# Key-latent rows loaded and split together with the k_a columns, first loads issued from two engines, output summed in two banks

### Which function is being tuned?

```python
u = rms_norm(x, g_in) @ w_in            # x: 512 x 1024
(q_a, k_a, v_a, q_idx, k_idx, w_idx, z_a, c_q, c_kv, k_rope, z_b, q_m, z_m) = split(u)
# A: 6 heads, keys chosen by an indexer
score = sum_h w_idx[h] * relu(q_idx[h] . k_idx)     # 8 index heads of 64
keep  = top_k(score where chunk(key) <= chunk(query), 128)
y_a   = softmax(norm(q_a) norm(k_a)^T / 8 - slope * |distance|, kept keys) @ v_a
# B: 6 heads, low-rank latents (c_q 256, c_kv 128), shared rotary key of 32
q, kv = norm(c_q) @ w_uq, norm(c_kv) @ w_ukv
y_b   = softmax(norm/rope(q) norm/rope([k_nope, k_rope])^T * 96**-0.5, chunk-causal) @ v
# M: 4 heads over 256 memory tokens
y_m   = softmax(norm(q_m) norm(norm(mem) @ w_mk)^T / 8) @ (norm(mem) @ w_mv)
out   = x + concat(y_a * silu(z_a), y_b * silu(z_b), y_m * silu(z_m)) @ w_out
```

### Which lines change?

- The load order holds `row.k` (the whole row block of `w0`: 128 key-latent columns, 32 of `k_rope`, 64 of `k_idx`) and `ka.k` (384 columns of `k_a`), both into the slot of chunk 8+k. Before, the key-latent columns and the other 96 were two loads into two places. `ka.0` and the first gains are issued from ScalarE ahead of its table load; the rest of the gains comes later.
- ScalarE and the subtracting engine split 608 columns of a chunk at once; before, 128 and 480 apart. All subtractions of chunks 8 to 15 are on GpSimd; before, all were on VectorE.
- The matmuls of the projections have the same sizes; `p.k.0` reads the first 128 columns of the joint slot.
- The output projection sums its two pieces of 256 columns in banks 6 and 7, with matmuls of 256 columns in place of 512. The lower half is stored from SyncE, the upper half from ScalarE.
- The doubled index key gets a tile of its own, filled by two copies; the mask is loaded early; the lists of all engines are redrawn (only their beginnings, and of two the ends, are shown).

```diff
@@ -33,7 +33,8 @@
-ROUNDS = [KVL, 512 + 264 + A_W + ROPE + HD, A_W + M_W + A_W, A_W + B_W + M_W, 2 * M_W, DM]
+KA_W = ROPE + HD + A_W
+ROUNDS = [KVL, 512 + 264 + KVL + KA_W, A_W + M_W + A_W, A_W + B_W + M_W, 2 * M_W, DM]
 KEY_LATENT, KEYS_A, VALUES_A, GATES, MEM, OUT = range(6)
@@ -43,9 +44,9 @@
     VALUES_A: [["qam"], [("va", 0), ("va", 1)], [("va", 2), ("va", 3)]],
     GATES: [["z"]],
     MEM: [[("mem", 0)], [("mem", 1)]],
-    OUT: [["out"]],
+    OUT: [[("out", 0), ("out", 1)]],
 }
-ACC_BANK = {"ckv": 2, "q_idx": 7, "qam": 7, "z": 6, ("mem", 0): 3, ("mem", 1): 4, "out": 6,
+ACC_BANK = {"ckv": 2, "q_idx": 7, "qam": 7, "z": 6, ("mem", 0): 3, ("mem", 1): 4, ("out", 0): 6, ("out", 1): 7,
             **{("ka", t): 3 + t for t in range(NT)}, **{("va", t): 3 + t for t in range(NT)}}
 O_BANKS = {"B": 7, "A": 3, "M": 4}
 T_BANKS = {"B": (2,), "A": (5, 2), "M": (5, 2)}
@@ -56,10 +57,9 @@
 W_WIDTH = max(ROUNDS)
 OWN_COLS = {KEYS_A: Q_IDX_W + IH + QL, VALUES_A: A_W + M_W, GATES: A_W + B_W + M_W, MEM: 0, OUT: DM}
-SPLIT = (KEY_LATENT, KEYS_A, VALUES_A, MEM)
+SPLIT = (KEYS_A, VALUES_A, MEM)
 OWN_HALF = 392
-KA_W = A_W + ROPE + HD
-N_RAW, N_HI, HI_WIDTH = 8, 4, 512
+N_RAW, N_HI, HI_WIDTH = 8, 4, KVL + KA_W
 WARM_UP = (512, 512, 128)
@@ -84,50 +84,49 @@
     LOADS: """
-        x.0 weights.0 weights.1 weights.8 weights.9 x.1 own.0 x_own.0 weights.10 weights.2 weights.11 x.2 x.3 x.4
-        keys_own.0 weights.3 keys_own.1 keys_own.2 tab.0 weights.12 weights.4 weights.5 x.5 weights.13 keys_own.3
-        keys_own.4 weights.6 x.6 weights.14 keys_own.5 weights.15 keys_own.6 keys_own.7 weights.7 x.7 weights.16 inadm.0
-        weights.17 weights.18 weights.19 u_split.0 weights.20 weights.21 weights.22 weights.24 weights.32 u_split.1
-        weights.25 mem.0 weights.23 weights.26 weights.27 mask.0 weights.33 weights.28 mem_sum.0 weights.29 weights.30
...
+        row.0 x.0 ka.1 ka.2 row.1 mask.0 x.1 row.2 x.2 ka.3 x.3 x_own.0 row.3 own.0 x.4 row.4 ka.4 ka.5 keys_own.0
+        keys_own.1 x.5 x.6 row.5 keys_own.2 keys_own.3 tab.0 keys_own.4 keys_own.5 ka.6 keys_own.6 keys_own.7 row.6 x.7
+        row.7 ka.7 weights.16 u_split.0 weights.17 weights.18 gain_rows.0 weights.19 u_split.1 inadm.0 weights.20
+        weights.21 weights.22 weights.23 mem.0 weights.32 weights.24 weights.33 weights.25 weights.34 weights.26
+        weights.27 mem_sum.0 weights.28 weights.35 weights.29 weights.36 weights.37 weights.40 weights.41 weights.38
...
     GPSIMD: """
-        add.1 add.2 add.3 add.4 clear.0 add.5 own_sum.0 add.6 add.7 x_sum.0 weights.16 weights.17 c_sum.0 weights.18
-        cq_sum.0 ka_sums.0 weights.19 k_sums.0 weights.20 k_sums.1 k_sums.2 weights.21 k_sums.3 weights.22 weights.32
...
+        weights.8 weights.9 weights.10 clear.0 add.1 weights.11 add.2 weights.12 weights.13 add.3 add.4 own_sum.0 add.5
+        add.6 weights.14 add.7 weights.15 x_sum.0 weights.16 weights.17 c_sum.0 weights.19 ka_sums.0 cq_sum.0 k_sums.0
+        weights.20 k_sums.1 k_sums.2 weights.21 k_sums.3 weights.22 b_q_sum.0 weights.23 weights.32 weights.33 q_sum.0
...
     SCALAR: """
-        x.0 weights.0 weights.8 weights.1 weights.9 x.1 x.2 weights.2 weights.10 sq.0 sq.1 x.3 x.4 own_sum.0 weights.11
-        sq.2 weights.3 sq.3 weights.12 sq.4 x.5 weights.4 weights.13 weights.14 x.6 sq.5 weights.15 sq.6 weights.5
...
+        ka.0 tables.0 x.0 weights.8 weights.9 sq.0 x.1 weights.10 x.2 x.3 sq.1 weights.11 own_sum.0 x.4 sq.2 sq.3
+        weights.12 weights.13 sq.4 x.5 x.6 sq.5 sq.6 weights.14 evac_q_idx.0 sq.7 x.7 q_idx_T.0 weights.15 weights.16
+        u_split.0 cq_T.0 evac_ckv.0 evac_ka.0 weights.17 sq_ka.0 evac_ka.1 sq_ka.1 evac_ka.2 evac_ka.3 weights.18
...
     VECTOR: """
-        weights.0 x.0 weights.8 weights.1 weights.9 own_scale.0 x.1 x.2 weights.2 weights.10 x.3 x.4 weights.11
-        weights.12 weights.3 x.5 weights.13 own_sum.0 x.6 weights.4 weights.5 weights.14 weights.15 weights.6 q_idx_T.0
-        x.7 weights.7 inadm.0 x_sum.0 evac_ckv.0 gains.0 cq_T.0 kidx_twice.0 c_sum.0 kidx_T.0 cq_sum.0 ka_sums.0 rel.0
...
-        scale_gates.0 mem.3 S.3 y.0 km_sums.0 S.4 S.5 km_scale.0 scale_gates.1 S.6 y.1 S.7 scale_gates.2 y.2 out.0 out.1
+        x.0 x.1 x.2 x.3 own_scale.0 x.4 x.5 x.6 own_sum.0 x.7 q_idx_T.0 x_sum.0 u_split.0 gains.0 evac_ckv.0
+        kidx_twice.0 c_sum.0 cq_T.0 weights.18 inadm.0 ka_sums.0 kidx_T.0 kr_rotate.0 rel.0 rel.1 rel.2 cq_sum.0 rel.3
...
+        topk.11 topk.12 mem.2 S.2 topk.13 topk.14 topk.15 mem.3 distances.0 S.3 scale_gates.0 y.0 S.4 km_sums.0 S.5
+        km_scale.0 scale_gates.1 y.1 S.6 S.7 scale_gates.2 y.2 out.0 out.1
     TENSOR: """
-        p.0.0 p.8.1 p.8.2 p.9.2 p.9.1 p.1.0 p.2.0 p.10.1 p.8.0 p.9.0 p.10.0 p.10.2 p.11.1 p.3.0 p.12.1 p.11.2 p.12.2
-        p.13.1 own_sum.0 p.11.0 p.12.0 p.13.0 p.14.0 p.15.0 p.13.2 q_idx_T.0 cq_T.0 p.14.2 p.4.0 p.5.0 x_sum.0 p.6.0
...
-        p.38.1 p.39.1 S.4 S.5 T.3 p.40.0 p.41.0 PV.3 T.4 T.5 km_T.0 PV.4 S.6 PV.5 p.42.0 y.1 T.6 S.7 p.43.0 p.44.0 T.7
-        PV.6 PV.7 p.45.0 y.2 p.46.0 p.47.0
+        p.8.2 p.0.0 p.8.1 p.9.2 p.9.1 p.10.1 p.1.0 p.10.2 p.11.2 p.2.0 p.3.0 p.8.0 p.9.0 p.11.1 p.12.1 p.12.2 p.13.1
+        p.4.0 own_sum.0 p.5.0 p.10.0 p.11.0 p.12.0 p.13.0 p.14.0 p.15.0 p.13.2 q_idx_T.0 p.14.1 p.6.0 x_sum.0 cq_T.0
...
+        p.35.1 p.27.0 p.28.0 PV.0 p.29.0 p.36.1 T.1 p.36.0 S.3 T.2 PV.1 p.30.0 PV.2 p.31.0 p.37.0 p.38.0 p.37.1 p.38.1
+        p.39.0 y.0 p.39.1 S.4 p.40.0 T.3 S.5 T.4 p.41.0 PV.3 PV.4 T.5 km_T.0 PV.5 S.6 S.7 p.42.0 y.1 T.6 T.7 p.43.0 PV.6
+        PV.7 p.44.0 y.2 p.45.0 p.46.0 p.47.0
@@ -197,11 +196,9 @@
         ka_sq, _ = place("ka_sq", [NT, A_W], F32, at_memT)
         kbT, at_kbT = place("kbT", [BH, SEQ])
         vb, at_vb = place("vb", [NT, B_W])
-        w_key_raw, _ = place("w_key_raw", [KC, KVL], F32, at_kbT)
-        w_key_lo, _ = place("w_key_lo", [KC, KVL], F32R, at_kbT)
-        w_key_hi, _ = place("w_key_hi", [KC, KVL], F32R, at_vb)
+        kidx_twice, _ = place("kidx_twice", [NT, 2 * HD], F32, at_vb)
         x_own, _ = place("x_own", [DM // 2])
-        ka, _ = place("ka", [NT, KA_W + HD])
+        ka, _ = place("ka", [NT, KA_W])
         kaT, _ = place("kaT", [AP_, SEQ], F32, at_ukv)
         va, _ = place("va", [NT, A_W], F32, at_xT)
         kvm, _ = place("kvm", [MT, 2 * M_W])
...
-        big = [index for kind, index in program(LOADS) if kind == "weights" and index >= KC]
+        big = list(range(KC, 2 * KC)) + [index for kind, index in program(LOADS) if kind == "weights"]
         big_place = {c: n for n, c in enumerate(big)}
...
+            return w_raw[:, big_place[c] % N_RAW, OWN_COLS[c // KC]:ROUNDS[c // KC]]
+        def lo_of(c):
+            return w_lo[:, big_place[c] % N_RAW, OWN_COLS[c // KC]:ROUNDS[c // KC]]
+        def hi_of(c):
             r = c // KC
-            return w_key_raw[:, c, :] if c < KC else w_raw[:, big_place[c] % N_RAW, OWN_COLS[r]:ROUNDS[r]]
-        def lo_of(c):
-            r = c // KC
-            return w_key_lo[:, c, :] if c < KC else w_lo[:, big_place[c] % N_RAW, OWN_COLS[r]:ROUNDS[r]]
-        def hi_of(c):
-            r = c // KC
-            return w_key_hi[:, c, :] if c < KC else w_hi[:, hi_place[c] % N_HI, 0:ROUNDS[r] - OWN_COLS[r]]
+            return w_hi[:, hi_place[c] % N_HI, 0:ROUNDS[r] - OWN_COLS[r]]
...
+        def load_row(eng, k):
+            eng.dma_start(raw_of(KC + k)[:, 0:KVL + ROPE + HD], in_["w0"][P * k:P * k + P, :]).then_inc(raw_in[k], 16)
+        def load_ka(eng, k):
+            eng.dma_start(raw_of(KC + k)[:, KVL + ROPE + HD:], in_["w1"][P * k:P * k + P, OWN_COLS[KEYS_A]:])\
+                .then_inc(raw_in[k], 16)
         block = ctx.enter_context(nc.Block())
...
                 if kind == "mask":
-                    wait_filled(sp, "ckv")
                     sp.dma_start(kbT[BD:BD + 1, :, :].rearrange("p h n -> p (h n)"), in_["chunk_mask"]).then_inc(mask_in, 16)
...
+                if kind == "gain_rows":
+                    sp.dma_start(gain[:, GAIN_COLS:], in_["gains"][:, GAIN_COLS:]).then_inc(gain_rows_in, 16)
+                if kind == "row":
+                    load_row(sp, index)
+                if kind == "ka":
+                    load_ka(sp, index)
+                if kind == "keys_own":
+                    k = index
+                    sp.dma_start(own_of(KC + k), in_["w1"][P * k:P * k + P, 0:OWN_COLS[KEYS_A]]).then_inc(keys_own_in[k], 16)
                 if kind == "weights":
                     c = index
                     r, k = divmod(c, KC)
-                    if c < KC:
-                        sp.dma_start(raw_of(c), in_["w0"][P * k:P * k + P, 0:KVL]).then_inc(key_in[k], 16)
-                    else:
-                        n = big_place[c]
-                        slot = n % N_RAW
-                        if n >= N_RAW:
-                            wait_chunk_used(sp, big[n - N_RAW])
-                        rows = slice(P * k, P * k + P)
-                        if r == KEYS_A:
```

(98 more changed lines are left out.)

25 lines of the change are left out of this document (10 added, 15 removed).

### What does the profiler show before the change?

The page is one execution under the profiler, slowest core; times in us unless marked ns, Lnnn a source line. Parts: engine busy times, 40 slices in busy tenths (PEclk is TensorE's granted clock), DMA queues, the critical chain, the costliest instruction groups (busy, mean ns, idle before and its releaser), DMA issues.

```text
span 136.5 us, 2134 instructions; the slowest of 8 cores (134.6 to 136.8 us)
## 1 busy us (share of the span) xinstructions
PE 121.2 (89%) x687; PEld 81.8 (60%) x687; DVE 85.0 (62%) x173; ACT 76.4 (56%) x156; POOL 57.6 (42%) x70
## 2 busy tenths in 40 slices
PE   5967999996999999999999699997999959999850
PEld 2455637871688767957979599431747726563310
DVE  1243472528662459969888999983999990833320
ACT  4260895253753977144857569940889927655100
POOL 0000057509508147919799900391590693500000
PEclk9999999999999999999999999999999999999999
DMA  4899999999999730687360607799298892080003
GB/s 122 175 255 299 291 303 322 313 273 301 328 321 317 239 128 7 212 241 257 73 223 18 214 20 212 235 305 364 71 292 214 266 248 110 5 292 13 0 0 77
DMA packets 12269, 27.16 MB, mean 199 GB/s; under 512 B 2401, under 2 KB 4833, under 8 KB 12129
## 3 DMA queue, kind: packets, MB, share of 16 engines
q1 hardware_dynamic: 12114, 26.92, 64.7%
q10 hardware_dynamic: 144, 0.11, 0.4%
HBM read 26.76 MB, written 0.26 MB: 198 GB/s over the span
## 4 chain that ended last, share of the span: by engine, by line
PE 39%; SPq 16%; DVE 14%; DMA 11%; POOL 6%; issue 5%; ACT 4%; DVEq 0%; ACTq 0%; POOLq 0%
DMA w_raw<-in_w 11%; PE bank L1076 9%; PE bank L1053 6%; PE bank L1085 5%; PE bank L1086 4%; PE bank L1088 4%; POOL kroot L540 3%; SPq L511 3%; SPq L512 3%; SPq L517 3%; DVE mT_lo L821 3%; SPq L503 3%; SPq L473 3%; DVE score L949 2%; DVE top L948 2%
## 5 line engine op out<-in xcount | busy, mean ns | idle before, releaser
L1085 PE MATMUL bank<-w_hi,hT_hi 128*128 128x480 f32 (+1 forms) x64 | 24.0, 375 | 2.1 <-ACT w_hi L625 1.2
L555 POOL TENSOR_TENSOR w_lo<-w_raw,w_hi 128x384 fp32r<-128x384 f32 (+1 forms) x16 | 19.1, 1206 | 9.7 <-ACT w_hi L625 9.6
L1088 PE MATMUL bank<-w_lo,hT_hi 128*128 128x480 f32 (+1 forms) x64 | 23.1, 360 | 0.0
L1086 PE MATMUL bank<-w_hi,hT_lo 128*128 128x480 f32 (+1 forms) x64 | 22.9, 358 | 0.0
L625 ACT ACTIVATE w_hi<-w_raw 128x480 fp32r<-128x480 f32 (+2 forms) x24 | 13.9, 582 | 15.0 <-DMA w_raw<-in_w 14.8
L1076 PE MATMUL bank<-w_raw,own_raw 128*64 128x392 f32 (+2 forms) x96 | 19.7, 519 | 2.3 <-DMA w_raw<-in_w 2.2
L561 POOL TENSOR_TENSOR x_acc<-x_acc,x_sq 128x512 f32<-128x512 f32 x7 | 9.8, 1397 | 25.0 <-ACT x_sq L625 19.9
L1085 PEld LDWEIGHTS bank<-w_hi,hT_hi 128*128 128x128 f32 x64 | 12.0, 188 | 6.1 <-issue 3.9
L1076 PEld LDWEIGHTS bank<-w_raw,own_raw 128*64 128x64 f32 x96 | 5.7, 135 | 12.1 <-issue 5.7
L1088 PEld LDWEIGHTS bank<-w_lo,hT_hi 128*128 128x128 f32 x64 | 12.0, 188 | 1.4 <-DVE w_lo L818 0.3
L1086 PEld LDWEIGHTS bank<-w_hi,hT_lo 128*128 128x128 f32 x64 | 12.0, 188 | 0.9
(11 more groups left out here) (196 smaller groups left out, 241.7 us busy)
## 6 DMA issues: line engine op xcount, KB each, us to landing
w_raw<-in_w SPq DMA_DIRECT2D x24, 512.0 KB, 5.3
w_raw<-in_w SPq DMA_DIRECT2D x8, 388.0 KB, 7.8
xT_raw<-in_xT SPq DMA_DIRECT2D x8, 256.0 KB, 6.2
w_raw<-in_w SPq DMA_DIRECT2D x8, 256.0 KB, 3.5
w_raw<-in_w SPq DMA_DIRECT2D x8, 192.0 KB, 5.7
memT_raw<-in_memT SPq DMA_DIRECT2D x1, 1024.0 KB, 7.8
mem_nat<-in_mem SPq DMA_DIRECT2D x1, 1024.0 KB, 8.2
uq<-in_w_uq SPq DMA_DIRECT2D x1, 576.0 KB, 3.9
```

What stands on the lines that cost most here:

```text
L555: nc.gpsimd.tensor_tensor(lo_of(c), raw_of(c), hi_of(c).bitcast(F32), ALU.subtract).then_inc(lo_pool_ready, 1)
L1085: nc.tensor.matmul(bank, t_hi[:, k, tile(t)], hi[:, cols], start=(k == 0), stop=False)
L1086: nc.tensor.matmul(bank, t_lo[:, k, tile(t)], hi[:, cols], start=False, stop=False)
L1088: return closes(key, nc.tensor.matmul(bank, t_hi[:, k, tile(t)], lo[:, cols], start=False, stop=(k == KC - 1)))
```

### How fast was the old version?

| | |
|---|---|
| median of 3 runs | 140.73 us (140.65 to 141.44) |
| the profiled execution's own time | 139.41 us |
| its span, slowest core | 136.5 us on the page, 136.8 us for the core of the answers |
| spans of the 8 cores | 134.6 to 136.8 us |
| busy: TensorE, VectorE, ScalarE, GpSimd | 121.2, 85.0, 76.4, 57.6 us |
| moved by DMA | 27.16 MB in 12,269 packets |

### Did it help?

Run time went down by 5.2%.

The changed kernel took 133.85 us (133.52 to 135.66), the kernel before 141.06 us in the runs beside it; the ratio is 0.948, 95% interval 0.943 to 0.953. That is 7.2 us less, where 2.3 us were forecast. The profiled execution took 133.61 us, its cores 127.9 to 131.8 us.

What follows compares the result with a forecast made beforehand. TensorE was taken as the bound, with 121.2 of 136.5 us in matmuls. Start 1.3 plus end 1.4 less 0.6 us gave 138.6 us from 140.73; easier loads' 0.2 us made it 138.4 us, range 136.4 to 140.4 us.

Steps and rivals of the forecast that it cites:

- Its worth lies at the two ends, small waits between: Whole kernel: projection matmuls stay as they are, so the change gains only at start and end; waits between are small.
- Neither is the limit there, so I count 0.2 us at most: Stretch to 45 us: fewer loads and VectorE freed of the splits gain 0.2 us at most.
- The start: First chunks: three loads issued at once from two engines let TensorE begin sooner, 1.0 to 1.5 us gained, 1.3 in the sum.
- `x` would be there soon after 4.56 us: Start: with three loads issued at once from two engines, x and the joint 608-column chunk arrive soon after 4.56 us.
- the matmul at 8.26 us: Start, kernel before: matmul of the first 480-column chunk, ahead of which TensorE stands 1.24 us.
- The split on GpSimd: Key round: a 608-column subtraction on GpSimd takes 1.6 to 1.9 us, a low is ready near 7 us, one short wait stays.
- The feared fall of GpSimd behind TensorE: First 40 us: GpSimd falls behind, root chains start some 3 us late, giving 142.2 us; slower by over 1% had 0.10.
- The end: After the last matmul: two store queues and an earlier first addition end the last issue some 1.4 us earlier.
- its cost term: Output chunks: 64 matmuls of 256 columns for 32 of 512 cost 0 to 0.12 us more per chunk, 0.6 us in all.

Runs made afterwards that it cites:

- The repeat: The changed kernel run again unchanged, beside the kernel before: 147.26 us (146.35 to 147.76) beside 139.22 us, not compared.
- four hybrids: Lists of one kernel up to the key round's end, the other's behind: old-then-new 1.003, with mended seam 0.979; new-then-old 0.994, with mended seam 149.17 us, not compared.

### Why was the prediction wrong?

The prediction was 138.4 us, from 1.3 us at the start, 1.4 us less 0.6 us at the end, and 0.2 us from easier loads. The direction was right, the time was 133.85 us. The largest cause of the 7.2 us is one that the sum held at nothing: the redrawn lists behind the key round (the first 45 us, in which the key latent and `k_a` are projected). Put alone into the kernel before, with old loads, splits, output bank and stores, that order gave a ratio of 0.979 (0.970 to 0.988), 2.9 us of 139.2, and brought the end of the last matmul from 130.96 to 127.44 us in the mean of the cores. With the new end, which alone gave 0.990, it gave 0.965 (0.958 to 0.972), 4.9 us of 140; the changed kernel had 0.948 (0.943 to 0.953).

- **"Its worth lies at the two ends, small waits between" failed.** The matmuls were read as a bound and the waits between them as too small to count. On the page TensorE was busy 121.2 us before and after; but between 45 and 120 us it idled 3.6 us in the mean of the cores before, and 1.5 us with the new order alone. The waits were in the trace before: 1.2 us for the scaled keys `k_nat`, 0.6 us for weight loads, 0.8 us for low parts and scores from VectorE. The scaled keys became ready at 77.56 us in the old and 77.28 us in the new order on one core; what changed is that TensorE still had matmuls to do ahead of them. The weight loads that were waited for on that core went out from 87.7 us on, in the new order from 83.3 us on. Of the 3.5 us at the last matmul, 2.1 us are this idle time, 0.7 us idle time behind 120 us, and 1.3 us busy time (121.7 us fell to 120.4 us for the same matmuls), less 0.5 us more idle time ahead of 45 us. Why the same matmuls take less was not tested.
- **"Neither is the limit there, so I count 0.2 us at most" failed too.** This was said of the loads and VectorE's splits up to 45 us. Between 10 and 45 us TensorE idled 2.4 us before, 1.3 us of it for weight loads and most of the rest for low parts of `x`; in the changed kernel it idled 0.1 us there. With the row blocks in two loads again it stayed at 0.0 us, so it is not the number of loads. Which of the rest did it, the order of the loads, the joint split or the splits on GpSimd, no run parts. The gain is hidden in the total by the late start.
- **The start was forecast as a gain of 1.3 us and is a loss.** The step that failed is that `x` would be there soon after 4.56 us. It was rounded at 4.91 to 7.27 us, depending on the core, and the first matmul of data came at 7.95 us and not 5.45 us. The forecast also counted from the matmul at 8.26 us, which was not TensorE's first: a narrow key-latent chunk gave it work from 5.54 us on, so that an earlier wide chunk had less idle time to take away than was counted. On every core 7 to 14 of the matmuls soon after the pause then took about 0.60 us in place of 0.38 us, where in the kernel before only three cores had so many; on the slowest core the granted clock was 0.52 between 10 and 15 us. With nothing changed but the first block of `x` issued ahead of the first row block, it was rounded at 3.84 to 4.30 us, and on the four cores of the profile that can be read the last matmul ended 2.9 us earlier than on the same cores of the changed kernel; over 18 core spans of each, taken together, the mean was 128.1 us against 130.0 us for the changed kernel. Issuing from two engines did not help `x`. The Trainium skill (DMA: Bandwidth & Descriptors, section "Issuing engines are not separate DMA queues") says that DMAs started by different engines run on the same 16 DMA engines and that starting them on several engines saves issue time only. The trace agrees as far as it goes: one load issued from ScalarE and `x` from SyncE both went out at 1.18 us, and `x` was there 5.4 us later. Why one place in the queue is worth about 2 us is open.
- **The split on GpSimd was sized a little high.** 1.6 to 1.9 us were estimated for 608 columns, 1.48 us was measured for most of them, and TensorE waited 0.6 us for low parts in all on the slowest core. The feared fall of GpSimd behind TensorE, with 142.2 us, did not come: by 43 us the changed kernel was 0.8 us ahead in spite of its start. VectorE did not gain what it lost in work, since GpSimd held it up (below).
- **The end was right in kind, its cost term wrong.** The new end alone gave a ratio of 0.990 (0.984 to 0.996), 1.4 us, where 0.8 us net was forecast. From the last matmul to the end of the span it took 3.5 us in place of 4.9 us, the 1.4 us that were forecast. The 0.6 us charged for twice as many matmuls is not there: all eight output chunks together took 7.91 us in the new form and 7.87 us in the old.
- **The joint loads and splits bring little net.** With the old order behind it, the new key round gave 0.994 (0.989 to 0.999) with the new end included, which alone is 0.990: its 0.7 us of lead at 43 us was gone by the last matmul, where a wait of 1.3 us had come up at the seam between the two orders. The last matmul of the changed kernel ends 0.6 us earlier than with the old key round and the same order and end. The 2.4 us of idle time that the new key round saves are spent on its start.

What stays open: the ratios leave up to 1.7% for the key round (0.965 against 0.948), the last matmuls only 0.6 us, and two executions of the changed kernel differ by 1.3 us there. The two ratios were taken at different times, at which the kernel before took 140.0 and 141.1 us. Some of the 7.2 us may be such variation: the two profiled executions, 139.41 and 133.61 us, are 5.8 us apart, and the changed kernel with the row blocks in two loads had 0.961 (0.953 to 0.969) at another time. The repeat meant to close this could not be compared.

### What carries over to other kernels?

A kernel at 89% of its busiest engine may still have some of the other 11% to give, and a list of waits of 1 us each is a sum that a redrawn order can collect: look for what could have been placed ahead of each wait, and for loads that wait for a slot. When a change touches structure and order at once, judge them apart, and look for waits at the seam of a hybrid before reading its time: here they were 0.9 to 2.9 us in three of four hybrids. Add up idle time by stretch of the run: a total near zero hid 2.4 us of waits saved and a start 2.5 us later. Check which load the first computation waits for: one place in the queue cost this kernel some 2 us.

### What did the runs show of the hardware?

- VectorE and GpSimd held each other up. VectorE's subtraction for `x` took 0.75 us with GpSimd idle, but 1.47 us when it started at 11.95 us during a GpSimd subtraction (11.38 to 12.87 us), ending 0.55 us after it. A GpSimd subtraction took 1.95 us in place of 1.49 us when it started at 15.36 us during a VectorE product (14.63 to 15.95 us). VectorE's eight subtractions for `x` took 10.2 us in the changed kernel, 7.2 us before. The Trainium skill (SBUF — State Buffer, section "SBUF: two separate sides") says that a VectorE instruction with two SBUF inputs and a GpSimd one that reads SBUF take a shared port pair exclusively, whichever starts first holding it for its whole length and the other blocking; these rows agree. So 12 us moved from VectorE to GpSimd did not all come back as free time.
- A pause of TensorE at the start was paid twice on every core: 0.8 to 3.2 us idle, then, up to 15 us, 7 to 14 matmuls at about 0.60 us in place of 0.38 us. On core 7 the granted clock shows it (0.52 between 10 and 15 us); on cores 1, 2, 5 and 6 it reads 1.00 over the same slow matmuls. A granted clock of 1.00 in the profile did not mean full speed here: the time of one matmul is the surer sign.
- Two matmuls of 256 columns cost hardly more than one of 512 in the fp32 output chunks, 7.91 against 7.87 us for all eight chunks.
